# Gate, recurrence output and attention output blocks with stationary tokens, and their sum transposed on TensorE

**Profile.** One profiled execution on the slowest core, in us unless ns is written; L12 is line 12 of the kernel. 1 busy time (PEld: TensorE's weight loads), 2 busy tenths in 40 slices (PEclk: granted clock), 3 DMA queues, 4 the chain that ended last, 5 costly groups with the idle time before them and its releaser, 6 DMA issues.

```text
span 2367.8 us, 26149 instructions
## 1 busy us (share of the span) xinstructions
PE 2104.2 (89%) x9156; PEld 1432.0 (60%) x9156; DVE 1489.7 (63%) x2127; ACT 566.1 (24%) x1090; POOL 761.8 (32%) x764
## 2 busy tenths in 40 slices
PE   4899999999999999999987878888888888888987
PEld 4788999989999998788443333333333333333433
DVE  5836867767876566568566566646665667566444
ACT  1012554453333333311111111111111111112111
POOL 0000010011110000015555554555555555554562
PEclk7899999999999999999988898888898888899998
DMA  9976776776987665678999999999999999999996
GB/s 355 385 225 212 236 245 221 245 232 233 364 319 249 215 246 165 226 274 338 398 421 422 421 422 422 422 422 422 422 422 421 421 421 422 422 421 410 414 423 272
DMA packets 215888, 807.94 MB, mean 341 GB/s; under 512 B 24796, under 2 KB 45940, under 8 KB 149492
## 3 DMA queue, kind: packets, MB, share of 16 engines
q0 software_dynamic: 92160, 604.02, 62.6%
q1 hardware_dynamic: 122984, 202.05, 25.2%
q10 hardware_dynamic: 656, 0.66, 0.1%
HBM read 804.57 MB, written 2.10 MB: 341 GB/s over the span
## 4 chain that ended last, share of the span: by engine, by line
PE 53%; DMA 20%; DVE 8%; POOL 7%; issue 6%; ACT 4%; SPq 1%; POOLq 0%; ACTq 0%; DVEq 0%
PE ps L561 53%; DMA front<-in_peer_u,arena 9%; DMA arena<-in_peer_u,arena 7%; DVE arena L1385 2%; POOL front L503 2%; DMA front<-in_w_ada 1%; DVE arena L1868 1%; POOL arena L503 1%; POOL arena L495 1%; POOL front L495 1%; DVE front L1868 1%; POOL arena L483 1%; DMA arena<-in_peer_v,arena 1%; DMA front<-in_peer_v,arena 1%; SPq L338 1%
## 5 line engine op out<-in xcount | busy, mean ns | idle before, releaser
L561 PE MATMUL ps<-arena 128*128 128x512 f32 (+5 forms) x2222 | 671.8, 456 | 113.8 <-ACT arena L1207 76.3
L561 PE MATMUL ps<-front,arena 128*128 128x512 f32 (+1 forms) x1344 | 636.1, 632 | 111.9 <-ACT arena L1207 99.2
L561 PEld LDWEIGHTS ps<-arena 128*128 128x128 f32 (+2 forms) x2222 | 389.3, 202 | 384.1 <-issue 281.2
L561 PEld LDWEIGHTS ps<-front,arena 128*128 128x128 f32 x1344 | 274.0, 207 | 468.6 <-issue 382.8
L1868 DVE CUSTOM_DVE_ANT_0 arena<-arena 128x2048 f32<-128x2048 f32 x120 | 274.4, 2293 | 267.8 <-DMA arena<-in_peer_u,arena 267.0
L1868 DVE CUSTOM_DVE_ANT_0 front<-front,arena 128x2048 f32<-128x2048 f32 x120 | 274.1, 2292 | 198.5 <-DMA front<-in_peer_u,arena 196.9
L561 PE MATMUL ps<-split_f,split_ring 128*128 128x256 f32 x896 | 256.5, 286 | 0.0
L1538 DVE TENSOR_TENSOR split_ring<-front,split_pada 128x2048 fp32r<-128x2048 f32 x72 | 164.9, 2292 | 124.9 <-ACT split_pada L1109 124.5
L1195 ACT ACTIVATE arena<-arena 128x4 f32<-128x4 f32 x64 | 13.3, 207 | 956.0 <-DVE arena L1848 942.7
L1109 ACT ACTIVATE split_pada<-front 128x2048 fp32r<-128x2048 f32 x70 | 134.0, 1914 | 254.7 <-PE ps L561 254.7
L561 PE MATMUL ps<-arena,front 128*128 128x256 f32 (+1 forms) x864 | 190.6, 380 | 4.7 <-DVE arena L1398 3.5
(11 more groups left out here) (261 smaller groups left out, 2811.7 us busy)
## 6 DMA issues: line engine op xcount, KB each, us to landing
front<-in_w_in SPq DMA_DIRECT2D x68, 1024.0 KB, 7.5
arena<-in_w_ada POOLq DMA_DIRECT2D x128, 512.0 KB, 6.0
front<-in_w_ada SPq DMA_DIRECT2D x64, 512.0 KB, 7.8
front<-in_w_rnn_out SPq DMA_DIRECT2D x16, 1024.0 KB, 5.8
front<-in_w_mla_out SPq DMA_DIRECT2D x16, 1024.0 KB, 5.1
front<-in_w_o SPq DMA_DIRECT2D x16, 1024.0 KB, 5.1
front<-in_peer_wq SPq DMA_DIRECT2D x13, 1024.0 KB, 6.1
arena<-in_w_ukv SPq DMA_DIRECT2D x16, 512.0 KB, 5.6
```

What stands on the lines that cost most here:

```text
L561: return pe.matmul(o, l, r, start=start, stop=stop, skip_group_check=True, **k)
```

**Old kernel.**

- time, median of 3 runs: 2364.71 us (2359.01 to 2364.75)
- the profiled execution's own time: 2369.45 us
- its span in the profile: 2367.8 us
- TensorE matmul busy: 2104.2 us (89%)
- VectorE busy: 1489.7 us (63%)
- ScalarE busy: 566.1 us (24%)
- GpSimd busy: 761.8 us (32%)
- read from HBM: 804.57 MB, 341 GB/s over the span
- share of TensorE in the chain that ended last: 53%
- share of DMA in that chain: 20%

**Task.**

```python
h = x * (1.0 + sc1) + sh1
proj = h @ w_in[l]
xr, gr, q_c, kv_c, k_r, g_rnn, g_mla = jnp.split(proj, IN_SPLITS, axis=-1)
y_rnn = rg_lru_branch(xr, gr, ...) @ w_rnn_out[l]          # (256, 2048) @ (2048, 2048)
y_mla = mla_branch(q_c, kv_c, k_r, ...) @ w_mla_out[l]     # (256, 2048) @ (2048, 2048)
mixed = (jax.nn.sigmoid(g_rnn) * y_rnn + jax.nn.sigmoid(g_mla) * y_mla) @ w_o[l]
x = layer_norm(DN_ALPHA * x + (1.0 + gt1) * mixed, ln1_g[l], ln1_b[l])
h = x * (1.0 + sc2) + sh2
y_ffn = peer_ffn(h, peer_wq[l], peer_keys[l], peer_u[l], peer_v[l])   # top-16 experts of 8 heads per token
x = layer_norm(DN_ALPHA * x + (1.0 + gt2) * y_ffn, ln2_g[l], ln2_b[l])
```

**Change tried.** The gate, recurrence output and attention output blocks take the form that the w_o blocks had: the tokens' high and low parts are stationary (two tiles of 128 tokens) and 512 weight columns move, so a k tile is 6 matmuls of 512 columns in place of 12 of 256. The outputs then have tokens on partitions. The mixed sum has to have channels on partitions for w_o, so TensorE transposes each of its four blocks of 1024 elements per partition (8 fp32 transposes of 128x128 each), after the second unit of the block that follows; ScalarE takes the high part out of PSUM, VectorE the low part. The third modulation and the transposes of the keys are moved between other units.

```diff
@@ -717,11 +717,16 @@
                 pe.wait_ge(wlo_ok, i + 1)
                 for k in range(4):
                     kt = 4 * s + k
-                    for m in range(4):
+                    for m in range(0 if b >= B_G else 4):
                         cols = slice(m * P, (m + 1) * P)
                         mm(o[:, m, :], wh[k // 2][:, k % 2, cols], hi[:, kt, :], kt == 0 and m % 2 == 0, False)
                         mm(o[:, m, :], wh[k // 2][:, k % 2, cols], lo[:, kt, :], False, False)
                         last = mm(o[:, m, :], wl[:, k, cols], hi[:, kt, :], False, kt == KT - 1)
+                    for T in range(NT if b >= B_G else 0):
+                        rows, ot = slice(T * P, (T + 1) * P), psblock(b)[:, T, :]
+                        mm(ot, hi[:, kt, rows], wh[k // 2][:, k % 2, :], kt == 0, False)
+                        mm(ot, hi[:, kt, rows], wl[:, k, :], False, False)
+                        last = mm(ot, lo[:, kt, rows], wh[k // 2][:, k % 2, :], False, kt == KT - 1)
                 last.then_inc(unit_used, 1)
 
             for h in range(HEADS):
...
                         evac(g, k2)
                         o = ps[:, 2 * k2:2 * k2 + 2, :]
-                        oc = o.rearrange("p b (h c) -> p (b h) c", h=2)
                         for s in range(RING):
                             pe.wait_ge(wlo_ok, g * 8 + (4 * (b0 + k2 - B_SPLIT) + s + 1))
                             ready(s)
@@ -770,19 +774,14 @@
                             for k in range(4):
                                 kt = 4 * s + k
                                 start, end = kt == 0, kt == KT - 1
-                                if token:
-                                    for T in range(NT):
-                                        rows = slice(T * P, (T + 1) * P)
-                                        mm(o[:, T, :], hi[:, kt, rows], wh[:, k, :], start, False)
-                                        mm(o[:, T, :], hi[:, kt, rows], wl[:, k, :], False, False)
-                                        last = mm(o[:, T, :], lo[:, kt, rows], wh[:, k, :], False, end)
-                                else:
-                                    for m in range(4):
-                                        cols = slice(m * P, (m + 1) * P)
-                                        mm(oc[:, m, :], wh[:, k, cols], hi[:, kt, :], start and m % 2 == 0, False)
-                                        mm(oc[:, m, :], wh[:, k, cols], lo[:, kt, :], False, False)
-                                        last = mm(oc[:, m, :], wl[:, k, cols], hi[:, kt, :], False, end)
+                                for T in range(NT):
+                                    rows = slice(T * P, (T + 1) * P)
+                                    mm(o[:, T, :], hi[:, kt, rows], wh[:, k, :], start, False)
+                                    mm(o[:, T, :], hi[:, kt, rows], wl[:, k, :], False, False)
+                                    last = mm(o[:, T, :], lo[:, kt, rows], wh[:, k, :], False, end)
                             last.then_inc(unit_used, 1)
+                            if behind is not None:
+                                behind(k2, s)
...
             modulation(0)
             split_blocks(B_RNN, S_HG, lambda g, k: pe.wait_ge(out_dve, g * 2 + (1 + k)), ready=lambda s: pe.wait_ge(slo_ok, 8))
             modulation(1)
-            attended_blocks(0, 1)
-            pe.wait_ge(in_keys, 16)
-            pe.wait_ge(mod_ok, 2)
-            for a in range(2):
-                last = pe.transpose(ps[:, 6, a * P:(a + 1) * P], keys[:, a, :], ident)
-            pe.wait_ge(in_ln_rows, 32)
-            pe.transpose(ps[:, 6, 2 * P:2 * P + 2 * KT], ln_rows, ident[0:2 * KT, 0:2 * KT]).then_inc(keys_t, 1)
-            attended_blocks(1, 2)
-            pe.wait_ge(keys_ok, 1)
-            modulation(2)
-            output_blocks(0, 1)
-            pe.wait_ge(mod_ok, 3)
+            def key_columns():
+
+                pe.wait_ge(in_keys, 16)
+                pe.wait_ge(mod_ok, 3)
+                for a in range(2):
+                    pe.transpose(ps[:, 6, a * P:(a + 1) * P], keys[:, a, :], ident)
+                pe.wait_ge(in_ln_rows, 32)
+                pe.transpose(ps[:, 6, 2 * P:2 * P + 2 * KT], ln_rows, ident[0:2 * KT, 0:2 * KT]).then_inc(keys_t, 1)
+
+            def mixed_columns(j):
+
+                pe.wait_ge(mix_ok, j + 1)
+                if j >= 2:
+                    pe.wait_ge(slo_ok, 12 + j - 1)
+                for a in range(4):
+                    for T in range(NT):
+                        last = pe.transpose(ps[:, 4 + 2 * (j % 2) + a // 2, a % 2 * S + T * P:a % 2 * S + (T + 1) * P],
+                                            at(R_G + 1024 * j + 512 * T + P * a, P), ident)
+                last.then_inc(mix_t, 1)
+
+            def behind_first(k, s):
+                if k == 0 and s == 1:
+                    modulation(2)
+                if k == 1 and s == 1:
+                    pe.wait_ge(mod_ok, 3)
+                    mixed_columns(0)
+
+            def behind_second(k, s):
+                if k == 0 and s == 0:
+                    key_columns()
+                if k == 0 and s == 1:
+                    pe.wait_ge(keys_ok, 1)
+                    mixed_columns(1)
+                if k == 1 and s == 1:
+                    mixed_columns(2)
+
+            def behind_output(k, s):
+                if k == 0 and s == 1:
+                    mixed_columns(3)
+
+            attended_blocks(0, 1, behind_first)
+            attended_blocks(1, 2, behind_second)
+            output_blocks(0, 1, behind_output)
             late_columns(6)
             output_blocks(1, 2)
...
@@ -1142,13 +1176,32 @@
             modulation(0)
             weights(B_RNN)
             modulation(1)
-            weights(B_MLA, rounds=1)
-            act.wait_ge(keys_t, 1)
-            A(at(W + 8448, 2 * P), ps[:, 6, 0:2 * P], ACT.Copy)
-            A(ln_cols, ps[:, 6, 2 * P:2 * P + 2 * KT], ACT.Copy).then_inc(keys_ok, 1)
-            weights(B_MLA, first=1, rounds=2)
-            modulation(2)
-            weights(B_O, rounds=1)
+
+            def mixed_high(j):
+                act.wait_ge(mix_t, j + 1)
+                A(split["w1"][:, 1024 * j:1024 * (j + 1)], ps[:, 4 + 2 * (j % 2):6 + 2 * (j % 2), :].rearrange("p b c -> p (b c)"), ACT.Copy).then_inc(mix_hi, 1)
+
+            def behind_first(k, s):
+                if k == 0 and s == 1:
+                    modulation(2)
+                if k == 1 and s == 1:
+                    mixed_high(0)
+
+            def behind_second(k, s):
+                if k == 0 and s == 0:
+                    act.wait_ge(keys_t, 1)
+                    A(at(W + 8448, 2 * P), ps[:, 6, 0:2 * P], ACT.Copy)
+                    A(ln_cols, ps[:, 6, 2 * P:2 * P + 2 * KT], ACT.Copy).then_inc(keys_ok, 1)
+                if s == 1:
+                    mixed_high(1 + k)
+
+            def behind_output(k, s):
+                if k == 0 and s == 1:
+                    mixed_high(3)
+
+            weights(B_MLA, rounds=1, behind=behind_first)
+            weights(B_MLA, first=1, rounds=2, behind=behind_second)
+            weights(B_O, rounds=1, behind=behind_output)
             for u in (2, 3, 4, 5, 6, 7):
                 weight(0, B_O + 2 + u // RING, u % RING)
 
@@ -1667,13 +1720,21 @@
                 k = b % 2
                 me.do(TT(gT_at(0, g, k), gT_at(0, g, k), gT_at(1, g, k), ALU.add))
                 me.wait()
-                cols = bass.ds(g * 2048 + 1024 * k, 1024)
-                V.tensor_copy(split["w1"][:, cols], gT_at(0, g, k)).then_inc(mix_ok, 1)
-                dve.wait_ge(mix_ok, g * 2 + (k + 1))
-                TT(split["g0"][:, cols], gT_at(0, g, k), split["w1"][:, cols].bitcast(F32), ALU.subtract).then_inc(slo_ok, 1)
+                dve.sem_inc(mix_ok, 1)
+
+            def mixed_low(j):
+                cols = slice(1024 * j, 1024 * (j + 1))
+                dve.wait_ge(mix_hi, j + 1)
+                TT(split["g0"][:, cols], ps[:, 4 + 2 * (j % 2):6 + 2 * (j % 2), :].rearrange("p b c -> p (b c)"),
+                   split["w1"][:, cols].bitcast(F32), ALU.subtract).then_inc(slo_ok, 1)
+
+            def mixed_rows(g, i):
+                if 2 * g + i // 4 and i % 4 == 1:
+                    mixed_low(2 * g + i // 4 - 1)
 
             weights(B_RNN, lambda g, b: gated(0, g, b), extra=last_rows)
-            weights(B_MLA, lambda g, b: gated(1, g, b), mixed)
+            two_blocks(0, B_MLA, lambda g, b: gated(1, g, b), mixed, mixed_rows)
+            two_blocks(1, B_MLA, lambda g, b: gated(1, g, b), mixed, mixed_rows)
 
             dve.wait_ge(in_ln1, 32)
             dve.wait_ge(mod_ok, 3)
...
-            weights(B_O, gated_out, residual, rounds=1)
+            two_blocks(0, B_O, gated_out, residual, lambda g, i: mixed_low(3) if i == 1 else None)
```

(16 more changed lines are left out.)

**After the run.** Change in run time: -0.42%.

The changed kernel takes 2354.82 us (median of 8 runs, 2350.32 to 2359.60) against 2364.32 us of the kernel before (8 runs, 2359.01 to 2365.45) in the same series: 9.5 us less, ratio 0.9958, 95% interval 0.9946 to 0.9970. A second series gave 2353.39 us (6 runs) against 2364.74 us (11 runs), ratio 0.9958 again (0.9945 to 0.9972). The two profiled executions differ by more, 2352.6 us of span against 2367.8 us. That pair overstates the gain: the profiled execution of before took 2369.45 us, above every timed run of that kernel in this study (2369.02 us at most).

The account below looks back on a forecast made before the run. The prediction took TensorE to bound the kernel where the change acts. Gains of 5, 10 and 1.5 us made 16.5 us; 8 us of added transposes left 8 us less, 2357 us, range 2346 to 2369.

Parts of the forecast that it names:

- The gross gain: In the gate, recurrence output and attention output blocks: the token form saves 16.5 us before added work.
- 5 us in the gate stretch: Six gate blocks behind the heads: 5 us saved, less than the 8.4 us from matmul starts.
- 6.7 us as the most that DMA's idle share allowed: Gate stretch of 133.6 us: DMA share already 0.95 at 343 GB/s, so at most 5%, 6.7 us, can come out.
- 10 us in the recurrence and attention output blocks: Four recurrence output and four attention output blocks: 10 us saved together by the token form.
- the two head blocks: Two gate blocks inside the head loop: 1.5 us saved by the token form.
- 1.4 us per block: Per block of 16 k tiles: 0.087 us saved per tile, 1.446 us against 1.359 us, 1.4 us per block.
- The transposes: 32 added fp32 transposes in TensorE's stream, four lots of eight at 1.97 us each: 8 us added.
- The moved work: Modulation and key transposes moved between other units: cost the same elsewhere, so no added time.
- the wait for VectorE at the start of w_o: Start of the w_o blocks: TensorE's short wait for VectorE stays; no size given.
- The strongest way to the other side: Each transpose lot waits 3 to 4 us more, gate stretch saves nothing: 2371 us; slower outcome given 0.11.

**Why the prediction was right in its sum, and where two of its terms were off.**

**The main cause.** The prediction said 8 us less. The kernel became 9.5 us faster, because the new form of the matmuls gained 17.5 us and what had to be added took back 6 to 8 us. A TensorE matmul of these split products starts 0.120 us after the one ahead when it moves 256 columns and 0.227 us after it when it moves 512. The 256 columns more add 0.107 us, which is one column for each cycle of the 2.4 GHz level that the granted clock of 1.00 stands for; so each matmul, with its weight load, pays about 13 ns whatever its length, and half as many matmuls pay it half as often. With the tokens still stationary but each matmul cut into two of 256 columns, a block went from 21.78 to 23.03 us and the kernel from 2354.8 to 2367.0 us, which is the time before (ratio 1.0011, 0.9999 to 1.0022). It is the count of matmuls with their loads, not which operand is stationary, that pays.

The Trainium skill, TensorE: Matmul & The Clock Gate, section Back-to-back issue gap, gives N/2.4 plus 2.5 ns for isolated matmuls at full clock and says that in a stream the weight loads share in the spacing. An estimate by its 2.5 ns would make the form worth a fifth of what it was; the trace has 13 ns, with a weight load for every matmul, and the measurement decides.

**The gross gain: right.** The prediction priced the form by the distance between starts and came to 16.5 us. With the form alone turned in the kernel before, it was 17.5 us (2347.05 against 2364.55 us). Its parts come out too, where the traces of these two kernels are compared at equal clocks. The prediction booked 5 us in the gate stretch, with 6.7 us as the most that DMA's idle share allowed (busy for 0.95 at 343 GB/s); the stretch fell from 145.4 to 140.0 us. It booked 10 us in the recurrence and attention output blocks; they gave 4.8 us (93.2 to 88.4) and 5.3 us (109.9 to 104.5 us up to VectorE's release in the w_o blocks). In the changed kernel the gate stretch fell by 7.8 us, to 137.6 us, but with 3.4 us less at the low clock, about 1.6 us; some 6.2 us are the form's. DMA then moved 361 GB/s at a share of 0.98, and 343 GB/s at 0.95 comes to the same 361 GB/s at a share of 1; the stretch in the chain of waits fell by 7.4 us. Within the rounding of the share the bound of 6.7 us held, and no run shows whether it would bind. What the two head blocks gave, booked at 1.5 us, can't be read from the traces, as the clock moves the time at which the gates begin by more. One price was a little high: 1.4 us per block came from a piece of 46.28 us that runs to the end of its last matmul. Up to the start of the next one it is 46.10 us, and a block gains 1.26 us.

**The transposes: the step that missed.** The prediction said "Eight took 1.97 us, so 8 us". That row is of eight transposes at a granted clock of 0.50, the 1.2 GHz level, after TensorE had stood waiting for the normalization. The added lots run between matmuls at a granted clock of 1.00 and take 0.87 us, as transposes of the same size do 9 us further on in the trace before. Made four times over, each lot took 3.49 us. And only three of the four lots are on the path: the one in the first w_o block lies in a wait for VectorE, which grew from 3.4 to 4.3 us when the lot was taken away. So 2.6 us are visible, and leaving all transposes out made the kernel 1.9 us faster (2353.39 to 2351.53 us).

**The moved work: a cost that the prediction put at nothing.** It said that the moved modulation "costs the same elsewhere" and that the wait for VectorE at the start of w_o stays. Before, this modulation (3.5 us of TensorE) stood in front of the first w_o block, 899.2 to 902.7 us of the trace, in a passage that VectorE set anyway: it had the layer norm rows to multiply (three operations, 6.8 us) before the weights of the third unit. Moved into the attention output blocks, it stands in a full stream of matmuls. The kernel with the form alone and the changed kernel without its transposes show the price. From the last attention output matmul to VectorE's release the passage shrank from 17.5 to 15.6 us, but the blocks ahead grew by 3.6 us (87.04 to 90.65 us). Together that is 1.7 us, and TensorE's wait for VectorE grew from 2.6 to 4.3 us. The kernel without transposes also keeps the sum's new way through ScalarE; its share in the 1.7 us was not measured apart. So what the prediction booked as 8 us of transposes was 2.7 us of transposes and 1.7 us of moved work in the traces.

**Where luck helped.** The medians put all that was added at 7.8 us (6.3 us by the second series), close to the 8 us booked, but the traces place only 4.4 us of it. That the booked sum fits is luck: a price nearly three times too high stood in for a cost that was left out and for one that nobody has placed.

**What stays open.** These are the 2 to 3.4 us between the 4.4 us of the traces and the 6.3 to 7.8 us of the medians; the intervals of the medians are about that wide. The clock can hide that much. In the attention head loop, instructions that are the same in every kernel take 21.29, 22.8 or 24.33 us from one profile to the next. The windows on them, first two in the changed kernel, then one in the kernel with the form alone:

```profile
281.20:305.53 24.33, 24.33 (x160) 23.02 (x160) 18.00 (x34) 7.54 (x13) 0.10 (x1) 0.86 0.40 131
369.72:392.53 22.81, 22.81 (x160) 21.49 (x160) 17.90 (x34) 7.54 (x13) 0.09 (x1) 0.93 0.42 136
281.01:302.30 21.29, 21.29 (x160) 19.98 (x160) 17.92 (x34) 7.54 (x13) 0.10 (x1) 1.00 0.46 149
```

TensorE is busy without a gap in all three; the granted clock averages 0.86, 0.93 and 1.00. From each to the next is 1.5 us. Whether the changed kernel draws more of these steps than the form alone was not tested, nor why the low clock in the gate stretch lasts 6.8 us in the kernel before and 3.4 us in the changed one.

**The strongest way to the other side** was that each lot would wait for the gated sum and the gate stretch save nothing. Neither came: from 792 to 888 us, where the first three lots lie, TensorE was busy without a gap in the changed kernel, the fourth lot lies in the wait for VectorE, and the gate stretch gave its part. Its price of 2371 us does not follow from its own terms: 11.5 us gained, 8 us for transposes and 12 to 16 us of waits give 2373 to 2377 us, and either number lies above the stated range.

**What to carry to other kernels.**

Price a change of matmul shape by the distance between starts, not by the mean duration in the profile, and look for the fixed part by comparing two lengths: here 13 ns of every 240 were all there was to win. Count such a piece up to the next start, not to the end of its last matmul. Price added work by a row at the clock that it will run at, read in the window of that row and of its new place. Before moving work, see whether it stands in somebody else's wait: of 3.5 us of modulation, 1.9 us showed there and 3.6 us in a full stream of matmuls, and a lot of transposes put into such a wait cost nothing. Before comparing one stretch of two traces, compare its granted clock: 1.6 us of a gain of 7.8 us were the clock's.

**What the runs showed of the hardware.**

Eight fp32 transposes of 128x128 take 0.87 us at a granted clock of 1.00 and 1.97 us at 0.50, each 109 ns or 246 ns, both in one kernel. Split fp32r matmuls with a weight load each start 0.120 us apart at 256 columns and 0.227 us apart at 512, whichever operand is stationary at 256: 13 ns beside the columns. The granted clock fell to 0.50 right behind 32 matmuls of one column in all eight traces, for 3.4 or 6.8 us, and 3.4 us of it cost 1.6 us. DMA busy for 0.95 of a stretch at 343 GB/s gave 361 GB/s, at a share of 0.98, when the matmuls took their weights sooner.
